# Latent norms of a hybrid diffusion block: sums of squares kept on all partitions

### What does this kernel compute?

```python
def rms_norm(x, g):
    xf = x.astype(jnp.float32)
    y = xf * lax.rsqrt(jnp.mean(xf * xf, axis=-1, keepdims=True) + EPS)
    return (y * g.astype(jnp.float32)).astype(x.dtype)

q  = (rms_norm(part[..., :MLA_Q_RANK], gq) @ w_uq)        # 256 features per token
ckv = part[..., MLA_Q_RANK:MLA_Q_RANK + MLA_KV_RANK]      # 128 features per token
kv = (rms_norm(ckv, gkv) @ w_ukv)
```

### What was edited?

The sums of squares are no longer made as columns (one matmul of a single column for each 128 tokens) and spread again by matmuls with the identity. Instead a 128x128 square of ones is the stationary operand and the squares move through, which leaves the sum of each token on all 128 partitions. ScalarE takes the root of whole tiles from PSUM into `low_sq`, VectorE takes the reciprocal of whole tiles in place, at the end of block 3, where it also multiplies. The two small reciprocals at block 2 and the matmuls at the end of block 3 are gone, and TensorE's wait for the transposed `sgu_wt` moves from block 3 to block 4.

```diff
 # ScalarE, n == 2
-                        act.wait_ge(s_lsum, l + 1)
-                        act.activation(col[:, 8:8 + nt], bank[6][:, 0:nt], ACT.Sqrt, bias=eps, scale=1.0 / 256)
-                        act.activation(col[:, 12:16], bank[6][:, 4:8], ACT.Sqrt, bias=eps, scale=1.0 / P).then_inc(s_lroot, 1)
+                        act.wait_ge(s_lsum, 2 * l + 2)
+                        act.activation(low_sq[:, 0, 0:width], bank[4][:, 0:width], ACT.Sqrt, bias=eps, scale=1.0 / 256).then_inc(s_lroot, 1)
+                        act.activation(low_sq[:, 2, :], bank[6][:, :], ACT.Sqrt, bias=eps, scale=1.0 / P).then_inc(s_lroot, 1)
 # TensorE, after block 2, 3 and 4
                         for c in range(2):
-                            column_sums(bank[6][:, 0:4], low_sq[:, c, :], c, nt, c == 1)
-                        for t in range(4):
-                            ins = pe.matmul(bank[6][:, 4 + t:5 + t], low_sq[:, 2, t * P:(t + 1) * P], ones[:, 0:1], start=False,
-                                            stop=True, skip_group_check=True)
+                            ins = pe.matmul(bank[4][:, 0:width], ones, low_sq[:, c, 0:width], start=(c == 0), stop=(c == 1))
                         ins.then_inc(s_lsum, 1)
-                    if n == 3:
-                        pe.wait_ge(s_lrstd, l + 1)
+                        pe.matmul(bank[6][:, :], ones, low_sq[:, 2, :], start=True, stop=True).then_inc(s_lsum, 1)
+                    if n == 4:
                         pe.wait_ge(s_wte, l + 1)
-                        rows_of(bank[4], col[:, 48:52], nt)
-                        rows_of(bank[5], col[:, 52:56], 4).then_inc(s_lbc, 1)
-                    if n == 4:
                         pe.wait_ge(s_wg, l + 1)
 # VectorE, n == 2
-                        dve.wait_ge(s_lroot, l + 1)
-                        dve.reciprocal(col[:, 48:48 + nt], col[:, 8:8 + nt])
-                        dve.reciprocal(col[:, 52:56], col[:, 12:16]).then_inc(s_lrstd, 1)
 # VectorE, n == 3
-                        dve.wait_ge(s_lbc, l + 1)
+                        dve.wait_ge(s_lroot, 2 * l + 2)
+                        dve.reciprocal(low_sq[:, 0, 0:width], low_sq[:, 0, 0:width]).then_inc(s_lrstd, 1)
+                        dve.reciprocal(low_sq[:, 2, :], low_sq[:, 2, :]).then_inc(s_lrstd, 1)
+                        dve.wait_ge(s_lrstd, 2 * l + 1)
                         for c in range(2):
-                            dve.tensor_tensor(q_low[:, c, 0:width], q_low[:, c, 0:width], bank[4][:, 0:width], ALU.mult).then_inc(s_low, 1)
-                        dve.tensor_tensor(kv_low[:, :], kv_low[:, :], bank[5][:, :], ALU.mult).then_inc(s_low, 1)
+                            dve.tensor_tensor(q_low[:, c, 0:width], q_low[:, c, 0:width], low_sq[:, 0, 0:width], ALU.mult).then_inc(s_low, 1)
+                        dve.wait_ge(s_lrstd, 2 * l + 2)
+                        dve.tensor_tensor(kv_low[:, :], kv_low[:, :], low_sq[:, 2, :], ALU.mult).then_inc(s_low, 1)
```

More of the change, by code:

```diff
@@ L301, in build @@
         s_wt, s_wte = sem("s_wt"), sem("s_wte")
-        s_lsq, s_lsum, s_lroot, s_lrstd, s_lbc, s_low = (sem(n) for n in (
-            "s_lsq", "s_lsum", "s_lroot", "s_lrstd", "s_lbc", "s_low"))
+        s_lsum, s_lroot, s_lrstd, s_low = (sem(n) for n in ("s_lsum", "s_lroot", "s_lrstd", "s_low"))
         s_up, s_qe, s_ke, s_ve, s_rot = (sem(n) for n in ("s_up", "s_qe", "s_ke", "s_ve", "s_rot"))
```

### What did one profiled run look like?

One profiled execution on the slowest core, in us unless ns is written; L12 is line 12 of the kernel. 1 busy time (PEld: TensorE's weight loads), 2 busy tenths in 40 slices (PEclk: granted clock), 3 DMA queues, 4 the chain that ended last, 5 costly groups with the idle time before them and its releaser, 6 DMA issues. The chain is left out here.

```text
span 931.3 us, 15158 instructions
## 1 busy us (share of the span) xinstructions
PE 841.8 (90%) x6042; PEld 717.3 (77%) x6042; DVE 552.3 (59%) x804; ACT 463.6 (50%) x637; POOL 78.3 (8%) x103
## 2 busy tenths in 40 slices
PE   2899999899998889999999557999999799999986
PEld 2668866766787789999999456887769599999974
DVE  1363312359534878777777465444385678888953
ACT  1363112068523666655665336422384557776734
POOL 0102001600012000000000132001301100000000
PEclk9799999999998599999999856999999799999996
DMA  9795897793021158888888792269163249999901
GB/s 324 239 307 150 279 321 248 227 343 97 29 91 46 42 172 277 291 297 279 292 287 280 252 267 85 79 220 320 40 203 125 72 136 321 346 341 329 349 34 46
DMA packets 165442, 197.49 MB, mean 212 GB/s; under 512 B 11346, under 2 KB 152572, under 8 KB 165372
## 3 DMA queue, kind: packets, MB, share of 16 engines
q1 hardware_dynamic: 160720, 180.70, 60.7%
q10 hardware_dynamic: 3500, 11.64, 3.2%
q0 software_dynamic: 1152, 4.19, 1.4%
HBM read 187.09 MB, written 9.44 MB: 211 GB/s over the span
## 5 line engine op out<-in xcount | busy, mean ns | idle before, releaser
L2068 DVE TENSOR_TENSOR w_lo<-raw,w_hi 128x2048 fp32r<-128x2048 f32 x96 | 219.4, 2290 | 37.6 <-ACT w_hi L1033 37.0
L1033 ACT ACTIVATE w_hi<-raw 128x2048 fp32r<-128x2048 f32 x96 | 183.5, 1913 | 64.8 <-PE bank L1178 55.8
L1176 PE MATMUL bank<-h_hi,w_hi 128*128 128x512 f32 (+2 forms) x288 | 105.4, 366 | 12.0 <-DVE h_lo L1860 10.1
L1176 PE MATMUL bank<-w_hi,xg_hi 128*128 128x256 f32 x384 | 111.1, 289 | 2.3 <-DVE xg_lo L2229 1.7
L1177 PE MATMUL bank<-w_lo,xg_hi 128*128 128x256 f32 x384 | 108.6, 283 | 0.0
L1178 PE MATMUL bank<-w_hi,xg_lo 128*128 128x256 f32 x384 | 108.6, 283 | 0.0
L1177 PE MATMUL bank<-h_lo,w_hi 128*128 128x512 f32 (+2 forms) x288 | 101.6, 353 | 0.0
L1178 PE MATMUL bank<-h_hi,w_lo 128*128 128x512 f32 (+2 forms) x288 | 101.5, 353 | 0.0
L1803 DVE TENSOR_TENSOR w_lo<-raw,w_hi 128x2048 fp32r<-128x2048 f32 (+1 forms) x20 | 45.4, 2277 | 54.1 <-ACT w_hi L808 54.0
L808 ACT ACTIVATE w_hi<-raw 128x2048 fp32r<-128x2048 f32 (+1 forms) x20 | 37.2, 1866 | 76.9 <-PE bank L1178 26.2
L1176 PEld LDWEIGHTS bank<-w_hi,xg_hi 128*128 128x128 f32 x384 | 73.4, 191 | 2.7 <-issue 2.6
(11 more groups left out here) (291 smaller groups left out, 1615.6 us busy)
## 6 DMA issues: line engine op xcount, KB each, us to landing
raw<-in_ada_w SPq DMA_DIRECT2D x48, 1024.0 KB, 10.2
raw<-in_moe_w_gate SPq DMA_DIRECT2D x32, 1024.0 KB, 6.0
raw<-in_moe_w_up SPq DMA_DIRECT2D x32, 1024.0 KB, 6.3
raw<-in_moe_w_down SPq DMA_DIRECT2D x32, 1024.0 KB, 5.0
raw<-in_w_in SPq DMA_DIRECT2D x14, 1024.0 KB, 10.5
raw<-in_w_out SPq DMA_DIRECT2D x8, 1024.0 KB, 9.1
y_rows<-y_sb ACTq DMA_DIRECT2D x16, 512.0 KB, 4.8
na_bias<-in_na_rpb SPq DMA_DIRECT2D x4, 384.0 KB, 8.7
```

What stands on the lines that cost most here:

```text
L1033: act.activation(w_hi[slot][:, :, :], raw[q][:, :, :], ACT.Copy).then_inc(split_hi, 1)
L1176: pe.matmul(dst, w_hi_, x_hi_, start=first, stop=False)
L2068: dve.tensor_tensor(w_lo[slot][:, :, :], raw[q][:, :, :], w_hi[slot][:, :, :].bitcast(F32), ALU.subtract).then_inc(split_lo, 1)
```

### How fast was the old version?

| | |
|---|---|
| Time, median of 3 runs | 933.02 us (931.19 to 935.28) |
| Time of the profiled execution | 933.12 us, span 931.3 us |
| TensorE (PE) busy | 841.8 us, 90% of the span |
| VectorE (DVE) busy | 552.3 us, 59% |
| ScalarE (ACT) busy | 463.6 us, 50% |
| Mean granted TensorE clock | 0.935 of full speed |
| Blocks 2 to 4 of the input projection, first layer | about 73 to 125 us from the span's start |
| The same, second layer | about 597 to 624 us |

### What was expected?

TensorE was taken to bound the input projection. To 933.0 us came 4.7 us first-layer loss and 2 us for the clock, less about 1 us given back and 0.4 us in the second layer: 938.3 us, between 933.5 and 942.5.

### Did it help?

Run time went up by 0.55%.

| | before | after |
|---|---|---|
| Time, median (lowest to highest) | 934.41 us (931.19 to 935.28), 6 runs | 939.12 us (935.69 to 942.0), 6 runs |
| Ratio after to before | | 1.0055, 95% interval 1.0038 to 1.0073 |
| Time of the profiled execution, its span | 933.12 us, 931.3 us | 936.92 us, 935.1 us |
| PE, DVE, ACT busy | 841.8, 552.3, 463.6 us | 843.5, 562.9, 465.0 us |
| Mean granted clock | 0.935 | 0.929 |

The kernel became slower by 0.55%, 4.7 us between the medians. VectorE is busy 10.6 us longer, although the number of its instructions is the same (804).

The account below looks back on a forecast made before the run.

Parts of the forecast that it names:

- The reciprocal's price: VectorE's wide reciprocals, both layers: about 6 ns a column, so 3.3 us for 512 columns and 1.7 us for 256.
- The rival: Wide reciprocals run at a multiply's pace, 0.7 us each; the stall nearly vanishes, 2 us saving remain, 931 us.
- The chain behind it: First layer, VectorE: after the split ending at 109.5 us, reciprocals 6.6, multiplies 2.0, copies 1.2 and 0.4; ends near 119.8 us.
- The place of the wait: First layer, middle of block 4: transposes due at 113.1 us, TensorE idle some 6.6 us for the row copy.
- the credit of 1.9 us: First layer, TensorE: the row matmuls, 107.7 to 109.6 us, counted as 1.9 us saved.
- The column sums: First layer, TensorE: removing them, 88.3 to 91.0 us, was counted as 2.7 us saved.
- The clock: After the idle gap in mid-block 4, first layer, the granted clock may fall to half, costing 1 to 3 us more.
- The second layer: No split ahead of reciprocals; row copy ends near 617.8 us, block 4 transposes 0.4 us earlier, saving mostly eaten by waiting.
- The sum: Whole kernel: 938.3 us, between 933.5 and 942.5; slower by over 0.5% given 0.57.
- about 1 us given back: About 1 us of the first layer's loss may come back in later waits.

### Why was the prediction right?

**The main cause, shown.** The changed kernel is slower because two reciprocals over whole tiles, 6.6 us together, stand in VectorE's queue ahead of a small copy (0.42 us, rows of the modulation) that TensorE waits for in the middle of block 4 of the first layer's input projection. With that copy moved ahead of them and nothing else changed, the kernel took 934.5 us, not 939.1; with a small root of ScalarE moved in both, it took 932.3 us with the copy ahead and 936.4 with the copy behind; with the reciprocals alone added to the kernel before it took 942.8 us against 933.8 (its trace shows a wait of 4.5 us and then 1.4 us from a lower clock; 2.5 us of the median are not explained).

**The reciprocal's price, right.** The price of a wide reciprocal was taken from the small ones, 203 ns for 8 columns and 252 ns for 16, about 6 ns a column, and estimated at 3.3 and 1.7 us for 512 and 256 columns. Measured: 3.35 and 3.29 us for 512, 1.75 us for 256; (3.35 - 1.75) / 256 is 6.2 ns a column. A multiply of 512 columns took 0.65 us on the same tiles. The rival, that wide reciprocals run at the pace of a multiply, is thereby out. The Trainium skill, "VectorE: DVE Perf Modes", section "First, the fixed hardware budget", says that the reciprocal is an iterative divide with a repeat count of 8; the trace shows only its cost, 3.3 us to 0.65 for a multiply, a factor of about 5.

**The chain behind it, right.** The weight split, the reciprocals, the multiplies and two copies were added up on VectorE, so that the row copy would end near 119.8 us; it ended at 120.6. The split ended 1.14 us later than in the kernel before, and the chain behind it was 0.3 us shorter than forecast. Of the 1.14 us, 0.3 were there before the changed part, and 0.85 come from block 3, which the prediction did not look at: ScalarE's wide roots (0.69 and 0.68 us, before 0.26 each) hold up a small root that the gating norm waits for, and TensorE waited 1.95 us in block 3, not 0.99. ScalarE before the change, then after it (the third row is the small root):

```profile
91.19 0.26 ACT L955 ACTIVATE col<-bank,const 128x4 f32<-128x4 f32 x1 [0.68 <-PE bank L1326]
91.36 0.26 ACT L956 ACTIVATE col<-bank,const 128x4 f32<-128x4 f32 x1
91.50 0.30 ACT L958 ACTIVATE col<-col,const 128x16 f32<-128x16 f32 x1
```

```profile
91.51 0.69 ACT L954 ACTIVATE low_sq<-bank,const 128x512 f32<-128x512 f32 x1 [0.68 <-PE bank L1325]
92.10 0.68 ACT L955 ACTIVATE low_sq<-bank,const 128x512 f32<-128x512 f32 x1
92.67 0.30 ACT L957 ACTIVATE col<-col,const 128x16 f32<-128x16 f32 x1
```

With the small root put ahead of the wide ones, and nothing else changed, that wait was gone and the kernel took 936.4 us.

**The place of the wait, partly wrong.** It was said that the transposes would be due at 113.1 us, as the row matmuls are gone, and that TensorE would then stand for 6.6 us. In the trace it stood for 1.81 us at the start of block 4, for the split weights, and for 2.57 us in its middle. In the kernel before, the row matmuls gave way to block 4 at 109.59 us and the split ended at 109.54: they had filled a gap that was there anyway. The step that failed is the credit of 1.9 us for them in the first layer; the forecast time did not suffer from it, since the end of the wait is set by VectorE. (The column sums ran from 88.42 to 91.02 us, 2.6 us, not 2.7 from 88.3; that changes nothing either.)

**The clock, in another place.** It was said that the granted clock might fall to half after the wait in mid-block, for 1 to 3 us more. In the changed kernel's trace it fell in the first half of block 4 (below: from 112 to 116 us at 0.58 of full, a mean of the two levels 2.4 and 1.2 GHz: matmuls of 512 columns start 0.43 us apart from 112.1 to 115.0 us, then 0.23), after the waits of 1.95 and 1.81 us. That half took 7.4 us (110.74 to 118.1), where the second half took 5.8, but TensorE had to wait for the copy until 120.6 us in any case, so this cost nothing. After the 2.57 us in mid-block the clock stayed at 1.00. When the wide roots were moved behind the small root, the same copy came 2.0 us earlier and TensorE's wait for it was as long (2.54 us), but the clock fell in the second half as well, which took 7.45 us, not 5.84, and 1.6 of the 2.0 us were lost again.

The changed kernel, the stretches around the fall (after the length: busy time and instructions of TensorE's matmuls, its weight loads, VectorE, ScalarE and GpSimd, then the granted clock, DMA share and GB/s):

```profile
108.00:112.00 4.00, 2.19 (x25) 1.33 (x17) 3.61 (x2) 0.26 (x1) 0.00 (x0) 0.99 0.47 130
112.00:116.00 4.00, 4.00 (x12) 3.14 (x11) 4.00 (x2) 0.00 (x0) 0.00 (x0) 0.58 1.09 359
116.00:120.00 4.00, 2.10 (x10) 1.38 (x8) 3.97 (x5) 0.00 (x0) 0.00 (x0) 1.00 1.10 348
```

**The second layer, right.** The transposes of its block 4 were forecast 0.4 us earlier, with the rest of the saving eaten by the same wait. Measured from the end of block 2 they come 0.44 us earlier (2.36 us late there, 1.92 us at the transposes), after a wait of 1.31 us where there were 0.36. It was said that no split stands ahead of the reciprocals there; one did, but it ended at 612.06 us and block 3, which the reciprocals also follow, at 612.10, so it cost nothing.

**The sum, closer than its parts by luck.** 938.3 us was forecast, 939.1 measured; as a change, 5.3 us over the 933.0 known then, against 4.7 us over the 934.4 measured in the comparison. The first layer's loss was put at 4.7 us, plus 1 to 3 for the clock, with about 1 us given back and 0.4 in the second layer; with 2 us for the clock that makes the 938.3. The trace has 5.2 us at the up-projection (0.85 of them from block 3, none from the clock), 2.75 us given back in block 7, and 2.9 us lost again at the start of the second layer's experts. The last two were not foreseen in this size and nearly cancel; that is luck.

### What carries over to other kernels?

Price a reciprocal by its columns along the free axis, not as an elementwise operation: the 512 sums held as four columns on 128 partitions took 0.18 and 0.15 us, the same values spread over 512 columns 3.3 us. The first of the small ones, in the kernel before:

```profile
91.64 0.18 DVE L1961 RECIPROCAL col<-col 128x4 f32<-128x4 f32 x1 [3.54 <-ACT col L956]
```

Before work is moved between engines, look at what stands behind it in the queue of the engine that takes it: a copy of 0.4 us that another engine waits for belongs ahead of any long work that nobody waits for yet. Matmuls that fill a wait for something else, as the row matmuls did here, cost nothing and save nothing; look at what ends last there before counting them.

### What did the runs show of the hardware?

TensorE's program was the same and so were its waits, but the clocks were two: with the row copy moved ahead of the reciprocals, TensorE waited 1.96 and 1.81 us as in the changed kernel, and the granted clock stayed 1.00 from 112 to 124 us, where the changed kernel had 0.58 from 112 to 116. And in the kernel before with the reciprocals added, the clock was 0.58 from 92 to 96 us, ahead of the added instructions, where the kernel before had 1.00. What decides it these runs do not tell.

All four traces of kernels with wide sums (the changed kernel and the three with instructions moved) take 54.3 us from the up-projection after block 4 to the end of block 7, and the two with column sums 57.1 us, whatever stood before: the gain of 2.75 us. In the kernel before, TensorE waits 2.7 us there for a row copy and the clock is 0.68 from 172 to 176 us; in the changed kernel it waits 1.5 us and the clock stays 1.00. The weights of that block landed 12.8 and 13.2 us after their issue in the two kernels with column sums, 11.8 or 11.9 us in the four with wide sums. Why the load is 1 us quicker is open.

All four also keep the low clock longer at the start of the second layer's experts. The rows of the kernel before, and then of the changed kernel:

```profile
748.00:752.00 4.00, 3.86 (x34) 3.65 (x32) 2.20 (x7) 1.09 (x2) 0.00 (x0) 1.00 0.57 168
```

```profile
749.00:753.00 4.00, 4.00 (x20) 4.00 (x20) 1.35 (x5) 1.09 (x2) 0.00 (x0) 0.50 0.46 136
753.00:757.00 4.00, 4.00 (x20) 3.97 (x19) 2.00 (x4) 0.00 (x0) 0.00 (x0) 0.50 0.31 126
```

The same 16 matmuls on the gates took 1.85 us and 3.41 us. No instruction of that stretch was changed; the cause was not tried.
